# Layer 0's modulation on four column strips of TensorE, and its scale made before the gate's rows

## The chip, the cores and the metric

The program runs on one core of a Trainium2 chip. The metric is the device time of one execution, in microseconds, as the median of several executions; lower is better. The engines are TensorE (PE, with its weight loads shown as PEld), VectorE (DVE), ScalarE (ACT), GpSimd (POOL) and SyncE (SP), which only issues transfers here. Each has its own instruction stream, and the streams meet at semaphores.

## The reference

Two blocks follow each other: a layer of an RWKV-7 mixer and one of differential attention over 512 tokens and a context of 256, and then two layers of a hybrid attention. The change is in the start of the first block's layer 0, whose arithmetic is this:

```python
mod = jax.nn.silu(c) @ ada_w[i] + ada_b[i]
shift, scale, gate = jnp.split(mod[:, None, :], 3, axis=-1)
modc = jax.nn.silu(c_ctx) @ ada_w[i] + ada_b[i]
shift_c, scale_c, gate_c = jnp.split(modc, 3)
h = rms_norm(x, norm_g[i]) * (1.0 + scale) + shift
hc = rms_norm(xc, norm_g[i]) * (1.0 + scale_c) + shift_c
...
proj = h @ w_in
...
x = x + gate * y
```

The width is 1024, so `ada_w[i]` is 1024 by 3072: 12.6 MB for two vectors, c and c_ctx. `h` needs the shift and the scale; the gate is needed only after the mixer.

## The kernel before

`Mix` is the program's first stage. It holds x transposed, 8 tiles (k) of 128 channels by 768 tokens (256 of the context, 512 latent), and makes h from it in two parts, `hT`: a high half and a low half, so that a product in fp32 quality is three passes. The projections then take one weight tile `wa` after another, 128 output columns each, equally split into `wah` (ScalarE, `split_hi`, L239) and `wal` (GpSimd, `split_lo`, L244).

**Modulation** (`Modulation`, L508 on). The 3072 outputs are six rows c of 512: 0 and 1 are the shift, 2 and 3 the scale, 4 and 5 the gate. The weights of a row come in four chunks of 256 input channels by 512 outputs, 512 KB each, 24 in all (order L638 on: row after row). SP loads them into a ring `wm` of eight (`load`, L526); chunk i waits until chunk i − 8 has been used. TensorE (`pe_chunks`, L545) takes the two columns of silu(c), silu(c_ctx) as its stationary operand and streams 512 columns of weights, twice a chunk, into two PSUM partitions; each fp32 matmul shows as two records. When a row is done, ScalarE copies its 2 by 512 values out (`act_row`, L556), TensorE turns them to columns with four small products (`pe_turn`, L567), and VectorE adds the bias (`dve_out`, L577). After all six rows, `dve_end` (L583, L586) makes AB = (1 + scale) · g, with two operations on 128 by 16 values.

**Norm** (`Norm`). ScalarE squares each k (L393) into a ring of three rows; TensorE adds up over channels with a matrix of ones (`pe_sum`, L398), in two parts of 256 and 512 tokens; ScalarE and VectorE make the root (`act_root`, `dve_root`); VectorE multiplies x by it, 8 times (L444). ScalarE modulates each k with AB as scale and the shift as bias (`act_modulate`, L451) and copies the high half (L456). The low half is the difference (`low`, L423): even k on VectorE, odd k on GpSimd.

**First products** (`pe_first`, `products_pe`, L284 to L286). The first two projection tiles are multiplied k by k, in PSUM banks 0 to 3, each k as soon as its low half is there. Behind them comes the third tile, by `product_pe` (L259 to L261).

**Order.** It is written out by hand, one list for each engine. SP: 24 chunks, three tiles of `wa`, then, once all low halves are made (`finished`), lw2 and further tiles. TensorE: chunk i, sum i for i below 8, a turn after the first chunk of the following row; then the first products. ScalarE: x's transfers, silu, squares 0 to 3, row 0, squares 4 to 7, row 1, root, rows 2 to 5, high halves of the first two weight tiles, modulation, and the mix of the first products (evacuation L696, scaling by `omu` L706). VectorE: rows 0 and 1, root and eight multiplications, rows 2 to 5, AB, low halves, then `omu` (L1061 to L1063) and the mix (L716, L720). GpSimd: low halves of the weight tiles 0 and 1, the odd low halves of h, memsets, the low half of tile 2.

Layer 1's modulation is done later, in the scan stage, by the class `Tiled`: there a chunk's 512 outputs are four products of 128 columns on four strips of 32 columns of the array (`pe_row`, L612), so that a row comes out as 128 partitions by 128, is copied once (L618), and is turned by one product with the constant `sel`.

Of the kernel before, what the change touches and what calls it, by code (L numbers as in the profile page):

```python
# [47 lines left out]
def constants():  # L48
# [57 lines left out]
    "mod_mm mod_row mod_tr mod_out "  # L106
# [261 lines left out]
class Norm:  # L368
# [77 lines left out]
    def act_modulate(self, e):  # L446
        for k in range(9):
            if k < 8:
# [59 lines left out]
class Modulation:  # L508

    def __init__(self, K, layer, ring, mrow, order, place, turned):
        self.K, self.layer, self.ring, self.mrow, self.turned = K, layer, ring, mrow, turned
        self.n, self.order, self.place = ring.shape[1], order, place
# [4 lines left out]
        self.tr0 = K.count("mod_tr", 6) if turned else None  # L520
# [8 lines left out]
    def row(self, c):  # L529
        bank, p = self.place(c)  # L530
        return self.K.psum[p:p + 2, bank, :], self.mrow[p:p + 2, c % self.mrow.shape[1], :]

    def pe_chunks(self, e, chunks):

        K = self.K
        for i in chunks:
            c, kk = self.order[i]
            e.wait_ge(self.sem[i % self.n], self.in0[i % self.n] + 16 * (i // self.n + 1))
            if kk == 0 and c >= 2:
                e.wait_ge(K.s.mod_row, self.row0 + c - 1)  # L540
        for d in range(2):
            for i in chunks:
                c, kk = self.order[i]
                rows = self.ring[:, i % self.n, :, :].rearrange("p (a b) n -> p a (b n)", a=2)
                m = e.matmul(self.row(c)[0], K.s0[:, 2 * kk + d, :], rows[:, d, :], start=kk + d == 0,  # L545
                             stop=kk + d == 4)
                if d == 1:
                    m.then_inc(K.s.mod_mm, 1)

    def act_row(self, e, c):  # L550
        last = max(i for i, x in enumerate(self.order) if x[0] == c)
        e.wait_ge(self.K.s.mod_mm, self.mm0 + last + 1)
        if self.turned and c >= 2:
            e.wait_ge(self.K.s.mod_tr, self.tr0 + c - 1)
        src, dst = self.row(c)
        e.activation(dst, src, ACT.Copy).then_inc(self.K.s.mod_row, 1)  # L556

    def pe_turn(self, e, c, out=None):
        K = self.K
        e.wait_ge(K.s.mod_row, self.row0 + c + 1)  # L560
        if out is None:
            out = K.psum[:, 2 + c % 2, 0:8]
            if c >= 2:
                e.wait_ge(K.s.mod_out, self.out0 + c - 1)
        src, p = self.row(c)[1], self.place(c)[1]
        for m in range(4):
            i = e.matmul(out[:, 2 * m:2 * m + 2], src[:, 128 * m:128 * m + 128], K.ident[p:p + 2, p:p + 2], start=True,  # L567
                         stop=True)
        return i.then_inc(K.s.mod_tr, 1) if self.turned else i

    def dve_out(self, e, c, src=None):
        K = self.K
        ab = K.Q("ada_b", 24 * self.layer, 24).unsqueeze(2).to_broadcast([128, 24, 2])
        if src is None:
            src = K.psum[:, 2 + c % 2, 0:8]
            e.wait_ge(K.s.mod_tr, self.tr0 + c + 1)
# [3 lines left out]
    def dve_end(self, e):  # L580
        K, AB = self.K, self.K.AB[:, self.layer]
        e.wait_ge(K.s.mod_out, self.out0 + 6)
        e.tensor_scalar(AB, K.modc[:, self.layer, 8:16, :], 1.0, None, ALU.add).then_inc(K.s.mod_out, 1)  # L583
        g = K.Q("norm_g", 8 * self.layer, 8).unsqueeze(2).to_broadcast([128, 8, 2])
        e.wait_ge(K.s.mod_out, self.out0 + 7)
# [5 lines left out]

class Tiled(Modulation):


    def __init__(self, K, layer, ring, mrow):
        self.K, self.layer, self.ring, self.mrow, self.n = K, layer, ring, mrow, 4
        self.order = [divmod(i, 4) for i in range(24)]
        s = K.s
        self.sem = [s.mod_in0, s.mod_in1, s.mod_in2, s.mod_in3]
        self.in0 = [K.count(f"mod_in{i}", 16 * 6) for i in range(4)]  # L600
        self.mm0, self.row0, self.out0 = (K.count("mod_" + w, k) for w, k in (("mm", 24), ("row", 6), ("out", 8)))

    def pe_row(self, e, c, out):

        K = self.K
        for kk in range(4):
            i = 4 * c + kk
            e.wait_ge(self.sem[i % 4], self.in0[i % 4] + 16 * (i // 4 + 1))
            rows = self.ring[:, i % 4, :, :].rearrange("p (a b) n -> p a (b n)", a=2)
            for d in range(2):  # L610
                for t in range(4):
                    m = e.matmul(out[32 * t:32 * t + 2, :], K.s0[:, 2 * kk + d, :], rows[:, d, 128 * t:128 * t + 128],  # L612
                                 start=kk + d == 0, stop=kk + d == 4)
            m.then_inc(K.s.mod_mm, 1)
# [15 lines left out]
class Mix:  # L630


    def __init__(self, K, c):
# [3 lines left out]
        for gp in range(8):  # L637
# [4 lines left out]
        self.mod = Modulation(K, 0, K.sb(cx, "wm", [8, 8, 128]), K.sb(cx, "mrow0", [2, 512]),  # L642
                              [divmod(i, 4) for i in range(24)], lambda c: (c % 2, 0), True)
# [34 lines left out]
    def pe_first(self, e):  # L678

        products_pe(self.K, e, self.W, self.hT, [(n, a, b, 2 * n + j) for n in range(2) for j, (a, b) in  # L680
                                                 enumerate(self.cols)], lambda k: self.norm.wait_lo(e, k))
# [329 lines left out]
    def pe(self, e):  # L1011
# [3 lines left out]
        for i in range(24):  # L1015
            self.mod.pe_chunks(e, (i,))
# [4 lines left out]
        self.mod.pe_turn(e, 5)  # L1021
        self.pe_first(e)
        e.wait_ge(s.tables, 16)
# [3 lines left out]
    def act(self, e):  # L1027
# [5 lines left out]
        for c in range(6):  # L1033
            for k in ((0, 1, 2, 3), (4, 5, 6, 7), (), (), (), ())[c]:
# [7 lines left out]
        self.mod.ready(e)  # L1042
        self.norm.act_modulate(e)
# [64 lines left out]
class Scan:  # L1108
# [195 lines left out]
    def dve_prepare(self, e, u):  # L1304
        s, ps, w, i = self.K.s, self.K.psum, u % 3, self.pp_use[u]
        if self.turn(u) is not None:
            e.wait_ge(s.pp_mm, self.turn_use[u] + 1)
            self.mod.dve_out(e, self.turn(u), ps[:, 0, 0:8])
            if u == 12:
                self.mod.dve_end(e)  # L1310
# [1889 lines left out]
```

## Time and profile before

| | |
|---|---|
| median of 3 runs | 2482.3 us (2482.24 to 2487.16) |
| profiled execution: span from first to last instruction | 2478.5 us |
| profiled execution: its own device time | not given beside the span |
| TensorE busy | 2104.4 us, 85% |
| VectorE busy | 1324.7 us, 53% |
| ScalarE busy | 1121.2 us, 45% |
| GpSimd busy | 681.2 us, 27% |
| mean granted TensorE clock | 0.943 of full speed |

The span leaves out what lies around the instructions; the runs shown are 3.7 to 8.7 us above it. Busy time is a matter of the whole program; the change is in its first twentieth, so the order of time in that stretch says more than the shares.

### The profile page before, as it was taken

What the parts mean: (1) busy time and instruction counts of PE and PEld (TensorE: products, weight loads), DVE (VectorE), ACT (ScalarE), POOL (GpSimd) and SP (SyncE); (2) the same over time, 40 slices, a digit from 0 to 9 for tenths busy, and PEclk for the clock granted to TensorE, in tenths of its full rate; (3) what the DMA queues carried; (4) which work ended last, traced back from release to release, by engine and by line L of the source; (5) the groups of instructions that cost most, each with busy time, mean ns of one, the idle gap of its engine ahead of it and who ended that gap; (6) DMA issues with size and microseconds to landing.
All of it is one profiled execution on the core that took longest, in us unless ns stands there. A gap on an engine that the chain in (4) does not pass through costs nothing.

```text
span 2478.5 us, 56181 instructions
## 1 busy us (share of the span) xinstructions
PE 2104.4 (85%) x24288; PEld 1587.0 (64%) x24288; DVE 1324.7 (53%) x2204; ACT 1121.2 (45%) x1861; POOL 681.2 (27%) x407
## 2 busy tenths in 40 slices
PE   8799999368887888877979999987898888898888
PEld 2587777257766766765766666654666665666666
DVE  1357878623434454553266666572456752466742
ACT  2466766423333334333155454543355553455552
POOL 0234444210001011023232222223434332443432
PEclk9899999679999999998999999998999998999998
DMA  7115545463233222214221111112222211222111
GB/s 264 75 51 152 160 128 159 140 174 101 80 115 98 65 66 72 67 35 165 89 82 60 55 51 56 43 34 92 70 77 70 75 60 64 73 86 69 60 68 68
DMA packets 156150, 221.30 MB, mean 89 GB/s; under 512 B 84480, under 2 KB 109312, under 8 KB 155136
## 3 DMA queue, kind: packets, MB, share of 16 engines
q1 hardware_dynamic: 144800, 174.45, 22.3%
q0 software_dynamic: 9952, 40.11, 5.3%
q8 instruction: 192, 3.15, 0.5%
q10 hardware_dynamic: 1152, 3.15, 0.3%
q14 instruction: 54, 0.44, 0.1%
HBM read 164.98 MB, written 42.21 MB: 84 GB/s over the span
## 4 chain that ended last, share of the span: by engine, by line
PE 39%; DVE 12%; ACT 8%; issue 6%; POOL 2%; DMA 1%; DVEq 0%; ACTq 0%; POOLq 0%; SPq 0%
PE ps L259 6%; PE ps L261 6%; PE ps L260 6%; PE ps L2269 2%; PE ps L2806 2%; PE ps L2229 1%; PE ps L2783 1%; PE ps L1362 1%; DVE Y L1510 1%; ACT p L2289 1%; DVE pc L2872 1%; ACT wbh L239 1%; PE ps L398 1%; PE ps L1352 1%; POOL wbl L244 1%
## 5 line engine op out<-in xcount | busy, mean ns | idle before, releaser
L244 POOL TENSOR_TENSOR wbl<-wb,wbh 128x1024 fp32r<-128x1024 f32 x128 | 308.6, 2412 | 651.2 <-ACT wbh L239 647.3
L259 PE MATMUL ps<-hTh,wah 128*128 128x512 f32 (+1 forms) x512 | 180.9, 353 | 17.4 <-POOL wal L244 10.9
L1510 DVE COPY_PREDICATED Y<-rc,ps 128x512 f32<-128x512 int32 x120 | 85.2, 730 | 195.6 <-ACT DE L1474 133.9
L259 PE MATMUL ps<-hT2h,wbh 128*128 128x512 f32 x416 | 180.2, 433 | 10.7 <-POOL wbl L244 10.7
L260 PE MATMUL ps<-hTl,wah 128*128 128x512 f32 (+1 forms) x512 | 175.2, 342 | 0.0
L261 PE MATMUL ps<-hTh,wal 128*128 128x512 f32 (+1 forms) x512 | 175.1, 342 | 0.0
L259 PE MATMUL ps<-hT1h,wbh 128*128 128x512 f32 (+1 forms) x432 | 168.0, 389 | 3.1 <-POOL hT1l L2410 3.1
L239 ACT ACTIVATE wbh<-wb 128x1024 fp32r<-128x1024 f32 x128 | 134.6, 1052 | 69.6 <-PE ps L1948 43.4
L261 PE MATMUL ps<-hT2h,wbl 128*128 128x512 f32 x416 | 164.6, 396 | 0.0
L260 PE MATMUL ps<-hT2l,wbh 128*128 128x512 f32 x416 | 163.5, 393 | 0.0
L244 POOL TENSOR_TENSOR wal<-wa,wah 128x1024 fp32r<-128x1024 f32 x34 | 103.0, 3031 | 220.1 <-ACT wah L239 220.1
L346 POOL TENSOR_TENSOR ro<-ro 128x256 f32<-128x256 f32 (+1 forms) x12 | 11.9, 996 | 537.0 <-DVE ro L330 537.0
L261 PE MATMUL ps<-hT1h,wbl 128*128 128x512 f32 (+1 forms) x432 | 156.4, 362 | 0.0
L260 PE MATMUL ps<-hT1l,wbh 128*128 128x512 f32 (+1 forms) x432 | 156.1, 361 | 0.0
L259 PEld LDWEIGHTS ps<-hTh,wah 128*128 128x128 f32 x512 | 100.1, 195 | 42.0 <-issue 17.5
L1471 ACT ACTIVATE DE<-ps 128x512 f32<-128x512 f32 x96 | 57.2, 596 | 123.6 <-PE ps L1384 123.0
L1474 ACT ACTIVATE DE<-ps 128x512 f32<-128x512 f32 x96 | 57.3, 597 | 115.2 <-PE ps L1362 114.2
L260 PEld LDWEIGHTS ps<-hTl,wah 128*128 128x128 f32 x512 | 100.1, 195 | 11.0 <-issue 1.4
L261 PEld LDWEIGHTS ps<-hTh,wal 128*128 128x128 f32 x512 | 100.1, 195 | 10.7
L2289 ACT ACTIVATE p<-ps,st,rqa 128x768 f32<-128x768 f32 x64 | 63.5, 992 | 91.9 <-DVE st L2333 90.8
L259 PEld LDWEIGHTS ps<-hT2h,wbh 128*128 128x128 f32 x416 | 78.9, 190 | 39.1 <-POOL wbl L244 14.6
L259 PEld LDWEIGHTS ps<-hT1h,wbh 128*128 128x128 f32 x432 | 81.6, 189 | 28.0 <-issue 10.5
(403 smaller groups left out, 5388.0 us busy)
## 6 DMA issues: line engine op xcount, KB each, us to landing
wb<-in_w_in SPq DMA_DIRECT2D x56, 512.0 KB, 3.5
s_str_dram<-s POOLq DMA_DIRECT2D x48, 576.0 KB, 8.7
wm<-in_ada SPq DMA_DIRECT2D x48, 512.0 KB, 5.1
bkv<-s_str_dram SPq DMA_DIRECT2D x96, 192.0 KB, 3.0
wa<-in_rw_in SPq DMA_DIRECT2D x34, 512.0 KB, 3.7
wb<-in_da_in SPq DMA_DIRECT2D x32, 512.0 KB, 3.5
ARI<-s_str_dram SPq DMA_DIRECT2D x96, 128.0 KB, 3.2
wb<-in_w_out SPq DMA_DIRECT2D x16, 512.0 KB, 3.5
```

Of the source, the lines that this page charges most:

```text
L239: e.activation(self.hi[:, n % 2], self.raw[:, n % 3], ACT.Copy).then_inc(self.K.s.w_hi, 1)
L244: e.tensor_tensor(self.lo[:, n % 2], self.raw[:, n % 3], self.hi[:, n % 2].bitcast(F32), ALU.subtract).then_inc(self.K.s.w_lo, 1)
L259: e.matmul(z, wh[:, k, :], hi[:, k, a:b], start=k == 0, stop=False)
L260: e.matmul(z, wh[:, k, :], lo[:, k, a:b], start=False, stop=False)
L261: m = e.matmul(z, wl[:, k, :], hi[:, k, a:b], start=False, stop=k == 7)
L398: m = e.matmul(self.K.psum[:, self.banks[j], 0:b - a], self.K.ones, self.rows[k % self.n][:, a:b], start=k == 0, stop=k == 7)
L1471: e.activation(self.DE[:, u % 2, 1 - l % 2, :, 0:256], banks[:, :, 0:256], ACT.Copy).then_inc(a, 1)
L1474: e.activation(self.DE[:, u % 2, 1 - l % 2, :, 256:512], banks[:, :, 256:512], ACT.Copy).then_inc(a, 1)
L1510: e.copy_predicated(self.Y[:, l - 1], twice(self.mY[l - 1]), banks[:, :, 0:256]).then_inc(v, 1)
L2269: m = e.matmul(psum[:, 3, :], v[:, n, :], self.aT[b][:, n, :], start=n == 0, stop=n == 5)
L2289: e.activation(self.p[cc][z % 3][:, :], psum[:, 4 + 2 * cc:6 + 2 * cc, :].rearrange("p a n -> p (a n)")[:, 0:768], ACT.Exp, scale=self.rq[ ...
L2806: m = e.matmul(psum[64 * j:64 * j + 64, 6, q0:512], v[:, y, 64 * j:64 * j + 64], self.aT[(2 * P + j) % 3][:, y, q0:512], start=y == 0, sto ...
```

## The change

Layer 0 gets a class of its own, `Early`, with the same layout of a row as `Tiled`: a chunk is four products of 128 columns, twice, on four column strips, into 128 PSUM columns of banks 6 and 7, which VectorE clears at the start (`mod_zero`). A row is copied as 128 by 128 and turned by one product with `sel`. AB is made after four rows. The chunks of rows 4 and 5 are loaded behind the three projection tiles; TensorE takes them ahead of steps 4 and 6 of the first products, ScalarE copies the two rows ahead of its modulation 6 and of the last high half, and their turns and bias sums come after the first products, ahead of `omu` on VectorE. `Tiled` keeps its work; it only shares code.

```diff
+    def pe_chunk(self, e, i, out):
+
+        c, kk = self.order[i]
+        e.wait_ge(self.sem[i % self.n], self.in0[i % self.n] + 16 * (i // self.n + 1))
+        rows = self.ring[:, i % self.n, :, :].rearrange("p (a b) n -> p a (b n)", a=2)
+        for d in range(2):
+            for t in range(4):
+                m = e.matmul(out[32 * t:32 * t + 2, :], self.K.s0[:, 2 * kk + d, :], rows[:, d, 128 * t:128 * t + 128],
+                             start=kk + d == 0, stop=kk + d == 4)
+        m.then_inc(self.K.s.mod_mm, 1)
...
+class Early(Modulation):
...
+    def acc(self, c):
+        return self.K.psum[:, 6 + c % 2, 0:128]
+
+    def place(self, c):
+
+        return self.K.psum[:, (2 if c < 4 else 4) + c % 2, 0:8]
+
+    def pe_part(self, e, i):
+        c, kk = self.order[i]
+        if kk == 0:
+            if c == 0:
+                e.wait_ge(self.K.s.mod_zero, 1)
+            if c >= 2:
+                e.wait_ge(self.K.s.mod_row, self.row0 + c - 1)
+        self.pe_chunk(e, i, self.acc(c))
...
+    def pe_turn(self, e, c):
         K = self.K
         e.wait_ge(K.s.mod_row, self.row0 + c + 1)
...
+        if c in (2, 3):
+            e.wait_ge(K.s.mod_out, self.out0 + c - 1)
+        e.matmul(self.place(c), self.mrow[:, c % 2, :], K.C("sel"), start=True, stop=True).then_inc(K.s.mod_tr, 1)
...
     def pe_first(self, e):
 
+        def ready(k):
+            if k in (4, 6):
+                for i in range(8 + 2 * k, 12 + 2 * k):
+                    self.mod.pe_part(e, i)
+            self.norm.wait_lo(e, k)
...
     def sp(self, e):
         K = self.K
-        for i in range(24):
+        for i in range(16):
             self.mod.load(e, i)
         for n in range(3):
             self.W.load(e, n)
+        for i in range(16, 24):
+            self.mod.load(e, i)
         self.norm.finished(e)
...
-        for i in range(24):
-            self.mod.pe_chunks(e, (i,))
+        for i in range(16):
+            self.mod.pe_part(e, i)
             if i < 8:
                 self.norm.pe_sum(e, i)
             if i % 4 == 0 and i:
                 self.mod.pe_turn(e, i // 4 - 1)
-        self.mod.pe_turn(e, 5)
+        self.mod.pe_turn(e, 3)
         self.pe_first(e)
+        for c in (4, 5):
+            self.mod.pe_turn(e, c)
...
-        for c in range(6):
-            for k in ((0, 1, 2, 3), (4, 5, 6, 7), (), (), (), ())[c]:
+        for c in range(4):
+            for k in ((0, 1, 2, 3), (4, 5, 6, 7), (), ())[c]:
...
-        self.mod.ready(e)
-        self.norm.act_modulate(e)
+        self.mod.scaled(e)
+        self.norm.act_modulate(e, {6: lambda: self.mod.act_row(e, 4), 8: lambda: self.mod.act_row(e, 5)})
...
+        e.memset(K.psum[:, 6:8, 0:128], 0.0).then_inc(s.mod_zero, 1)
         e.wait_ge(s.par, 16)
-        for c in range(6):
-            self.mod.dve_out(e, c)
+        for c in range(4):
+            self.mod.dve_row(e, c)
             if c == 1:
                 self.norm.dve_root(e)
-        self.mod.dve_end(e)
+        self.mod.dve_end(e, 4)
         for k in range(0, 8, 2):
             self.norm.low(e, k)
+        for c in (4, 5):
+            self.mod.dve_row(e, c)
         self.norm.finished(e)
```

## Rows read from the trace of the kernel before

**Rows 1.** The page, busy us (share of the span) and instructions of each engine.

```profile
PE 2104.4 (85%) x24288; PEld 1587.0 (64%) x24288; DVE 1324.7 (53%) x2204; ACT 1121.2 (45%) x1861; POOL 681.2 (27%) x407
```

**Rows 2.** Order of time, 15 to 43 us: start, us, engine, line, out<-in, count [idle before].

```profile
15.00 2.10 PE L398 MATMUL ps<-row,con 128*128 128x256 f32 x4 [2.52 <-ACT row L393]
...
20.94 0.84 ACT L393 ACTIVATE row<-xT 128x768 f32<-128x768 f32 x1 [1.43 <-DMA xT<-in_x]
...
24.73 1.88 PE L545 MATMUL ps<-wm,s 128*2 128x512 f32 x4
...
26.54 1.56 PE L398 MATMUL ps<-row,con 128*128 128x256 f32 x4
...
28.02 1.88 PE L545 MATMUL ps<-wm,s 128*2 128x512 f32 x4
...
28.45 0.08 PEld L545 LDWEIGHTS ps<-wm,s 128*2 128x2 f32 x1 [0.34 <-issue]
...
42.28 1.28 ACT L202 ACT_TABLE_LOAD   x1 [0.89 <-PE ps L398]
```

**Rows 3.** Order of time, 48 to 112 us: root, AB, first products and what follows.

```profile
48.72 7.04 DVE L444 TENSOR_TENSOR xT<-xT,R 128x768 f32<-128x768 f32 x8
...
75.74 4.64 POOL L244 TENSOR_TENSOR wal<-wa,wah 128x1024 fp32r<-128x1024 f32 x2 [75.31 <-ACT wah L239]
...
75.86 0.17 DVE L577 TENSOR_TENSOR modc<-ps,par 128x8 f32<-128x8 f32 x1 [6.80 <-PE ps L567]
...
80.45 2.50 ACT L451 ACTIVATE xT<-xT,modc,AB 128x256 f32<-128x256 f32 x4 [3.84 <-DVE AB L586]
...
84.82 0.55 PE L284 MATMUL ps<-hTh,wah 128*128 128x256 f32 x1 [9.00 <-DVE hTl L423]
...
98.08 1.06 DVE L1061 TENSOR_SCALAR omu<-par 128x26 f32<-128x26 f32 x1 [1.81 <-POOL hTl L423]
...
104.33 0.96 DVE L716 TENSOR_TENSOR ss<-pad 128x769 f32<-128x769 f32 x1 [5.16 <-ACT pad L696]
...
111.07 0.55 PE L259 MATMUL ps<-hTh,wah 128*128 128x256 f32 x1 [6.43 <-issue]
```

**Rows 4.** Order of time in the scan stage, one row of the later modulation.

```profile
531.06 1.93 PE L612 MATMUL ps<-wm,s 128*2 128x128 f32 x64 [0.60 <-DVE BK L1323]
...
532.91 0.42 PEld L1352 LDWEIGHTS ps<-con,DE 128*128 128x128 f32 x4 [0.22 <-issue]
```

**Rows 5.** Windows: span, busy PE, PEld, DVE, ACT, POOL; PEclk, DMA, GB/s. A matmul.

```profile
15.87:19.29 3.42, 3.42 (x5) 0.34 (x4) 0.00 (x0) 1.47 (x2) 0.00 (x0) 0.50 1.03 407
...
84.80:90.90 6.10, 6.08 (x19) 5.23 (x20) 0.96 (x1) 6.10 (x11) 3.19 (x2) 0.50 0.00 0
...
200.20:203.61 3.41, 1.32 (x11) 1.33 (x12) 3.12 (x2) 2.29 (x4) 3.05 (x2) 1.00 1.00 270
...
203.61:207.00 3.39, 3.39 (x18) 3.29 (x17) 3.39 (x3) 0.23 (x1) 2.21 (x2) 0.50 1.00 245
...
202.28 0.39 PE L259 MATMUL ps<-hTh,wah 128*128 128x256 f32 x1 [2.50 <-POOL wal L244]
```

**Rows 6.** Order of time, GpSimd's low half of a tile beside VectorE's sum.

```profile
108.62 2.35 POOL L244 TENSOR_TENSOR wal<-wa,wah 128x1024 fp32r<-128x1024 f32 x1 [9.34 <-ACT wah L239]
...
109.34 2.46 DVE L716 TENSOR_TENSOR ss<-pad 128x769 f32<-128x769 f32 x1 [2.86 <-ACT pad L696]
```

**Rows 7.** Order of time within the first products.

```profile
91.31 1.30 ACT L451 ACTIVATE xT<-xT,modc,AB 128x256 f32<-128x256 f32 x2
...
93.42 1.85 POOL L423 TENSOR_TENSOR hTl<-xT,hTh 128x768 fp32r<-128x768 f32 x1 [2.02 <-ACT hTh L456]
...
96.08 0.28 PE L284 MATMUL ps<-hTh,wah 128*128 128x256 f32 x1
```

**Rows 8.** Transfers of wm (until 90 us) and of wa (until 130 us): us to landing.

```profile
DMA to landing us min/median/max: 3.3/4.6/17.0
...
DMA to landing us min/median/max: 3.4/6.0/8.0
```

More of the change, by code:

```diff
@@ L444, in dve_root, with act_modulate @@
             e.tensor_tensor(self.x[:, k, :], self.x[:, k, :], self.R[:, :], ALU.mult).then_inc(self.mul, 1)
-    def act_modulate(self, e):
+    def act_modulate(self, e, beside):
         for k in range(9):
+            if k in beside:
+                beside[k]()
             if k < 8:
@@ L508, with __init__ @@
 class Modulation:
-    def __init__(self, K, layer, ring, mrow, order, place, turned):
-        self.K, self.layer, self.ring, self.mrow, self.turned = K, layer, ring, mrow, turned
-        self.n, self.order, self.place = ring.shape[1], order, place
+    def __init__(self, K, layer, ring, mrow):
+        self.K, self.layer, self.ring, self.mrow = K, layer, ring, mrow
+        self.n = ring.shape[1]
+        self.order = [divmod(i, 4) for i in range(24)]
         s = K.s
@@ L527, in load @@
             "p a (b n) -> p (a b) n", b=4)).then_inc(self.sem[i % self.n], 16)
[L529 to L540, printed above, removed]
-        for d in range(2):
[L542 to L569, printed above, removed]
@@ L572, in dve_out, with dve_end @@
+    def dve_out(self, e, c, src):
         K = self.K
         ab = K.Q("ada_b", 24 * self.layer, 24).unsqueeze(2).to_broadcast([128, 24, 2])
-        if src is None:
-            src = K.psum[:, 2 + c % 2, 0:8]
-            e.wait_ge(K.s.mod_tr, self.tr0 + c + 1)
         e.tensor_tensor(K.modc[:, self.layer, 4 * c:4 * c + 4, :], src.rearrange("p (m s) -> p m s", s=2),
                         ab[:, 4 * c:4 * c + 4, :], ALU.add).then_inc(K.s.mod_out, 1)
-    def dve_end(self, e):
+    def dve_end(self, e, rows):
@@ L581, in dve_end @@
         K, AB = self.K, self.K.AB[:, self.layer]
[L582 removed]
+        e.wait_ge(K.s.mod_out, self.out0 + rows)
         e.tensor_scalar(AB, K.modc[:, self.layer, 8:16, :], 1.0, None, ALU.add).then_inc(K.s.mod_out, 1)
         g = K.Q("norm_g", 8 * self.layer, 8).unsqueeze(2).to_broadcast([128, 8, 2])
[L585 removed]
+        e.wait_ge(K.s.mod_out, self.out0 + rows + 1)
         e.tensor_tensor(AB, AB, g, ALU.mult).then_inc(K.s.mod_out, 1)
@@ L589, in ready, with __init__, act_row, dve_row @@
         e.wait_ge(self.K.s.mod_out, self.out0 + 8)
+class Early(Modulation):
+    def __init__(self, K, ring, mrow):
+        super().__init__(K, 0, ring, mrow)
+        self.tr0 = K.count("mod_tr", 6)
+    def acc(self, c):
[10 more added lines that the diff above has]
+        self.pe_chunk(e, i, self.acc(c))
+    def act_row(self, e, c):
+        e.wait_ge(self.K.s.mod_mm, self.mm0 + 4 * c + 4)
+        if c >= 2:
+            e.wait_ge(self.K.s.mod_tr, self.tr0 + c - 1)
+        e.activation(self.mrow[:, c % 2, :], self.acc(c), ACT.Copy).then_inc(self.K.s.mod_row, 1)
+    def pe_turn(self, e, c):
+        K = self.K
+        e.wait_ge(K.s.mod_row, self.row0 + c + 1)
+        if c in (2, 3):
+            e.wait_ge(K.s.mod_out, self.out0 + c - 1)
+        e.matmul(self.place(c), self.mrow[:, c % 2, :], K.C("sel"), start=True, stop=True).then_inc(K.s.mod_tr, 1)
+    def dve_row(self, e, c):
+        e.wait_ge(self.K.s.mod_tr, self.tr0 + c + 1)
+        self.dve_out(e, c, self.place(c))
+    def scaled(self, e):
+        e.wait_ge(self.K.s.mod_out, self.out0 + 6)
@@ L592 @@
 class Tiled(Modulation):
     def __init__(self, K, layer, ring, mrow):
[L596 to L601, printed above, removed]
-    def pe_row(self, e, c, out):
[L605 to L614, printed above, removed]
+        super().__init__(K, layer, ring, mrow)
@@ L616, in act_row @@
+    def pe_row(self, e, c, out):
+        for i in range(4 * c, 4 * c + 4):
+            self.pe_chunk(e, i, out)
     def act_row(self, e, c, src):
@@ L641, in __init__ @@
         self.x = K.sb(cx, "xT0", [8, NT])
-        self.mod = Modulation(K, 0, K.sb(cx, "wm", [8, 8, 128]), K.sb(cx, "mrow0", [2, 512]),
-                              [divmod(i, 4) for i in range(24)], lambda c: (c % 2, 0), True)
+        self.mod = Early(K, K.sb(cx, "wm", [8, 8, 128]), K.sb(cx, "mrow0", [2, 128]))
         A = lambda k, s: K.AB[:, 0, k, s:s + 1]
```

8 lines of the change are left out of this document (3 added, 5 removed).

## The prediction

> **What bounds the kernel now.** I read the page's busy shares first [rows 1]: TensorE is busy for 85% of the span. That is an average over the program, and the change touches only its first 105 us and the place where they hand over, so I went on to the order of time in that stretch. In [rows 2] the modulation and the sums of squares share TensorE. One step of chunk and sum is 28.02 − 24.73 = 3.29 us: 1.81 for the chunk (24.73 to 26.54) and 1.48 for the sum. From 20 us on TensorE has no gap up to the eighth and last sum, on whose end ScalarE's table load for the root starts, at 42.28. In [rows 3] VectorE's last of eight multiplications by the root ends at 48.72 + 7.04 = 55.76, and then everything waits for rows 3 to 5 of the modulation: ScalarE, waiting for AB, modulates from 80.45, and TensorE's first product starts at 84.82 after 9.00 us of idleness. From there TensorE is the bound. Its first products end at 111.07 − 6.43 = 104.64; the 6.43 us of idleness behind them end with the third tile's low half, made from 108.62 on [rows 6]. At full clock one of the eight steps takes (104.64 − 96.08) / 4 = 2.1 us [rows 7]. The chain to be shortened is: last sum, root, eight multiplications, AB, first product.
>
> **Part 1, the chunks.** The same form runs in the scan stage [rows 4]: a row of four chunks, 64 records, goes from 531.06 to the next weight load's start at 532.91, that is 1.85 us, or 0.46 a chunk, against 1.81. The price of changing between the narrow and the full shape is not shown cleanly. Before, a chunk's four records follow each other by 28.45 − 28.02 = 0.43 us, so it costs 1.81 − 1.72 = 0.09 beyond them, and after the scan's row the next weight load waited 0.22 us. From below a change costs nothing more than is in these pitches; from above I take the length of one record, 0.27 us, for each of 20 changes (16 among the sums, 4 among the products), 5.4 us. I take 0.05 per chunk, because the sums' neighbours in [rows 2] show 0.09: a chunk is 0.52 and a step 2.0 us. The Trainium skill (TensorEngine Tiling (Array Packing), Key Properties) says that changing the tiling mode drains TensorE. If the drain were the whole record, the sum would be 2467.6 us; the 0.22 us of [rows 4] holds at most a short one.
>
> Now the inputs bind first. The first sum waits for the first square until 15.00, and the fourth square waits for x until 20.94 [rows 2]. x comes by ScalarE's queue, side by side with SP's first eight chunks, and the change leaves both alone, so these two times stay. The clock: it is granted at 1.2 GHz from 15.87 to 19.29, with TensorE busy all the time [rows 5], and at 2.4 behind that: the records of a chunk follow each other in 0.43 us [rows 2] for 512 columns, half of what they take at 1.2. With less work in the first chunk I take 1.2 for all of 15.0 to 19.3: first sum 2.6 us (two records each of 256 and 512 columns, at full clock 3 × 0.43 = 1.3, twice that), chunk 0.9 (twice 0.46), and the second sum from 18.5, with 0.8 us of it at half clock, ends at 20.4. Then six steps of 2.0 and one turn, which I put at 0.3: the last sum ends at 20.4 + 12.0 + 0.3 = 32.7, instead of 42.28. (The fourth square is ready at 21.8 and its sum starts at 22.9; the later four run from 23.3 in 0.84 each, ahead of their sums.) Root and multiplications start 9.6 us earlier. The memset of two banks costs nothing: VectorE has no other work before the first weights have landed.
>
> **Part 2, AB from four rows.** Root to first multiplication is 48.72 − 42.28 = 6.44, so the multiplications start at 39.1 and alone end at 46.2. But ScalarE's two splits of the first projection tiles now come right behind row 3: the last sum at 32.7, then ScalarE's root, which must be over before VectorE's 6.44 are (I put it at 3.5 us), row 2 and its turn at 36.6, three chunks, row 3 at 38.3, splits 38.4 to 40.4. So GpSimd's two low halves, 4.64 us in all [rows 3], fall among the multiplications. In [rows 6] VectorE's sum, which takes 0.96 alone [rows 3], takes 2.46 beside such a low half, and ends at 111.80, 0.83 us after it: it stood until the low half was done. So the multiplications end at 46.2 + 4.6 = 50.8. Without that it would be 46.2; both ends stay for the range. The Trainium skill (SBUF — State Buffer) has this as an exclusive lock between a VectorE operation with two SBUF inputs and a GpSimd one; the rows agree.
>
> Rows 2 and 3 then cost VectorE 0.2 each (0.17 alone), and AB two short operations. Before, the two took 4.4 us, from 75.86 + 0.17 to 80.45, beside GpSimd's low halves; these are now over at 45, so 0.2 each. AB is finished at 51.6, ScalarE starts 28.8 us earlier, and the first product is at 84.82 − 28.8 = 56.0. What hides the rest: the chunks 12 to 15 are loaded when chunks 4 to 7 are done; the last is issued near 31.5 and lands 3.3 to 4.6 us later (at worst 17.0, [rows 8]): 48.5 at worst, still before 50.8. SP issues the three projection tiles behind it, without a wait; they land 3.4 to 8.0 us later, by 40, just as they are split. The eight gate chunks come behind these and have until 67.
>
> **Part 3, the gate among the products.** Count from the first product, before at 84.82 with its end at +19.8. TensorE reaches step 4 at +11.3 (96.08) [rows 7]. Row 4 costs 1.9 there and 0.1 for the change: +13.3. ScalarE's row 4 stands ahead of its modulation 6, which began at +6.5 and so now waits until +13.7. Its high half of 5 is queued behind: +14.9 to 15.7; GpSimd's low half 5, 1.85 us, at +17.6. TensorE has done step 4 at +15.4 and stalls 2.2 us. Step 5 ends at +19.7, row 5 at +21.8, step 6 at +23.9. ScalarE's row 5 stands ahead of the last high half, which ends at +23.0, and low half 7 at +24.9: a stall of 1.1. Step 7 ends at +27.1, or +27.2 with the modelled end of the last record. In place of 19.8: 7.4 us lost, 4.1 work and 3.3 stalls.
>
> **Part 4, behind the products.** VectorE's rows 4 and 5 wait for turns that TensorE issues after all products, and the two omu operations are queued behind them. Before, these ran under the products at 98.08. Turns, two rows and two omu: 0.2 + 0.25 + 0.2 + 0.3, so VectorE's sum and ScalarE's scaled copies, which began at 104.33, begin 1.3 us later against the end of the products. Low half 7 ends 2.2 us before the products' end where it was 6.4 before, and SP holds lw2 and tiles 3 to 5 until then: the tiles landed within 8.0 us of issue [rows 8], so tile 3 near +32; it is split at +34.3. That is hidden with 2 us to spare; with that cover gone, the loss is what it is later.
>
> **Sum.** 28.8 − 7.4 − 1.3 = 20.1 us. Against the profiled span of 2478.5 that is 2458.4; the page gives no other time of that execution, and the median shown lies 3.8 above the span, so 2482.3 − 20.1 = 2462.2.
>
> **The clock inside the products.** The granted clock is 0.50 from 84.80 to 90.90, and I keep those 3 us: TensorE will have been idle for 17 us. The same group, [rows 5], also shows an idle time of 2.50 us, with 1.32 us of work in 3.41, behind which the clock was 0.50 for 3.4 us. My stalls are 2.2 and 1.1. None falls, or both fall: 0 to 3.4 us. I take 0, as the stalls are shorter, and leave the other end in the range.
>
> **Rivals.** (a) *Low halves and multiplications don't collide* (tiles landing late, or an order in which they miss): 46.2 in place of 50.8, 2457.6 us. For it: nothing but luck; against it [rows 6]. 8%. (b) *The narrow work costs more*: changes of shape at 0.27, clock up one stretch late (+1.7), one or two falls at the stalls: 3 to 9 us lost, 2465 to 2471. For it the 2.50 us row, and the skill's rule named in part 1. 18%. (c) *The early AB isn't early*, because rows 2 and 3 wait for weights: by the worst landing it costs nothing; it would have to be 40 us late. 1%, 2482. (d) *Slower.* TensorE's clock stays at 1.2 GHz through both stretches, as the thin chunks leave it less to do: eight steps of 4.0 instead of 2.0 put the last sum at 48, 15 us later; the products lose another 14 and the rows 4. Loss 33, so 2495. It turns the sign once 40 us of TensorE's work between 15 and 85 run at half clock, each costing half a microsecond. Against it: in [rows 5] TensorE, busy throughout, had its full clock back behind 19.29, and the sums with their full shape are still 1.5 of each 2.0 us. 3%.
>
> **How the numbers follow.** My forecast has 70%. A measurement of this kernel tells 0.2%, 5 us, from no change. Faster by more: forecast, (a), (b), 0.96; within: 0.01; slower: 0.03. The range 2456 to 2470 takes in (a) and most of (b).
>
> **What would show it.** Chunks of 0.5 us before the sums; last sum at 32 to 33; multiplications spread over 11 to 12 us with two low halves of 2.4 to 3.3 between; AB at 51 to 52; first product at 55 to 57; two idle times before the steps 5 and 7; the last product of the first tiles near 83; VectorE's omu behind it; the next product near 91 instead of 111.07. It is wrong if the last sum ends after 36, if AB is behind 56 us, if the products take over 31 us, or if the gain at 111 us is given back later.

## The result, and the profile after

The changed kernel takes 2466.9 us in the median of its five executions (2460.8 to 2470.4), the kernel before 2482.2 beside it. The ratio is 0.9929, with a 95% interval of 0.9910 to 0.9948. Executions scatter by more than I had seen from three of them. Over everything measured in this study, b_again among it, the kernel before has 64 executions, from 2473.4 to 2493.1 with a mean of 2483.3 (standard deviation 4.6); the changed one has 15, mean 2464.0 (3.9). That is 19.3 us faster, give or take 2.3 (95%), where 20.1 were forecast.

These are lines of the page of the kernel after: its span, its busy shares (the line that answers to [rows 1]) and the queue that brings the engines' instructions:

```profile
span 2465.9 us, 56685 instructions
...
PE 2071.1 (84%) x24540; PEld 1585.2 (64%) x24540; DVE 1325.5 (54%) x2205; ACT 1119.8 (45%) x1861; POOL 681.7 (28%) x407
...
q8 instruction: 194, 3.18, 0.5%
```

VectorE, ScalarE and GpSimd are as busy as before; TensorE has 33 us less to do. Next, the order of time up to the first products, the columns as in [rows 2] and [rows 3]:

```profile
14.58 2.93 PE L398 MATMUL ps<-row,con 128*128 128x256 f32 x4 [4.98 <-ACT row L393]
17.44 1.03 PE L536 MATMUL ps<-wm,s 128*2 128x128 f32 x16
...
24.25 0.62 PE L536 MATMUL ps<-wm,s 128*2 128x128 f32 x16
...
24.80 1.56 PE L398 MATMUL ps<-row,con 128*128 128x256 f32 x4
...
28.45 0.62 PE L536 MATMUL ps<-wm,s 128*2 128x128 f32 x16
...
30.48 0.62 PE L536 MATMUL ps<-wm,s 128*2 128x128 f32 x16
...
32.62 1.28 ACT L202 ACT_TABLE_LOAD   x1 [1.17 <-PE ps L398]
...
38.43 11.33 DVE L444 TENSOR_TENSOR xT<-xT,R 128x768 f32<-128x768 f32 x8
...
39.82 5.65 POOL L244 TENSOR_TENSOR wal<-wa,wah 128x1024 fp32r<-128x1024 f32 x2 [39.39 <-ACT wah L239]
...
49.68 0.22 DVE L543 TENSOR_TENSOR modc<-ps,par 128x8 f32<-128x8 f32 x2
49.94 0.17 DVE L550 TENSOR_SCALAR AB<-modc 128x16 f32<-128x16 f32 x1
50.15 0.17 DVE L553 TENSOR_TENSOR AB<-AB,par 128x16 f32<-128x16 f32 x1
...
54.73 0.55 PE L284 MATMUL ps<-hTh,wah 128*128 128x256 f32 x1 [15.84 <-DVE hTl L423]
```

The first sum comes 0.4 us sooner than before and now takes 2.9 us. That is the pace of half clock: later sums take 1.56, and the chunk behind it takes 1.03 us where a later one takes 0.62. The granted clock that the window view shows there (columns as in [rows 5]) is 1.00 all the same, and does not fit these lengths:

```profile
15.90:19.30 3.40, 3.40 (x21) 1.22 (x21) 0.00 (x0) 1.69 (x2) 0.00 (x0) 1.00 1.03 403
```

So "half clock" for this stretch is read from the lengths and not from the granted clock. At 24.25 a chunk begins, at 24.80 its sum: 0.55 us, and a step without a turn, 28.45 to 30.48, is 2.03. The last sum ends at 32.6. The multiplications take 11.33 us where they took 7.04, and two low halves lie within them that take 5.65 us from start to end instead of 4.64. AB's two operations are 0.17 us each, and the first product comes at 54.73 instead of 84.82.

The first products and what follows them, which answers to the rest of [rows 3] and to [rows 7]:

```profile
65.69 1.93 PE L536 MATMUL ps<-wm,s 128*2 128x128 f32 x64
...
67.68 0.28 ACT L586 ACTIVATE mrow<-ps 128x128 f32<-128x128 f32 x1 [6.36 <-PE ps L536]
...
71.83 0.39 PE L284 MATMUL ps<-hTh,wah 128*128 128x256 f32 x1 [1.91 <-POOL hTl L423]
...
74.11 1.16 PE L536 MATMUL ps<-wm,s 128*2 128x128 f32 x35
...
79.07 0.39 PE L284 MATMUL ps<-hTh,wah 128*128 128x256 f32 x1 [0.73 <-POOL hTl L423]
...
81.27 0.51 PE L593 MATMUL ps<-con,mrow 128*128 128x8 f32 x4
81.59 0.39 DVE L543 TENSOR_TENSOR modc<-ps,par 128x8 f32<-128x8 f32 x2 [8.79 <-PE ps L593]
81.90 0.18 DVE L1071 TENSOR_SCALAR omu<-par 128x26 f32<-128x26 f32 x1
...
82.19 1.12 ACT L709 ACTIVATE tl<-pad,omu 128x256 f32<-128x256 f32 x2 [1.16 <-DVE omu L1072]
...
88.95 0.55 PE L259 MATMUL ps<-hTh,wah 128*128 128x256 f32 x1 [7.17 <-issue]
```

Row 4's 64 records stand between steps 3 and 4 and row 5's between 5 and 6, 1.9 us each. ScalarE's copy of row 4 had waited 6.36 us for it; TensorE then stops for 1.91 us before step 5, and for 0.73 before step 7, both for GpSimd's low half. The bias sums and omu come behind all of it, at 81.59 and 81.90, and ScalarE's scaled copy waits 1.16 us for omu. The third tile's product is at 88.95, 22.1 us ahead of the kernel before.

**Where it went then.** I laid the two traces over each other from the end, matmul by matmul: after the third tile both kernels issue the same ones. The lead is how much sooner a matmul starts than the same one in the first profile of the kernel before; its place is given by the time there. In this pair of profiles the lead is 22.1 us at the third tile, 21.6 at 200 us, 21.1 at 507, but 10.2 at 1150, and 12.6 at the end. Ten microseconds seem to be given back within the scan stage, which the change doesn't touch. That was the first question for the experiments. The second was what each part is worth.

### The profile page after: what moved, and what is told of

It is laid out like the page before. It is cut to its first block, busy times and chain, and to the rows that moved or that the text cites. A ratio compares the mean times of both kernels' runs of the same rounds, so it can differ in the third digit from the quotient of the medians.

```text
span 2465.9 us, 56685 instructions
## 1 busy us (share of the span) xinstructions
PE 2071.1 (84%) x24540; PEld 1585.2 (64%) x24540; DVE 1325.5 (54%) x2205; ACT 1119.8 (45%) x1861; POOL 681.7 (28%) x407
## 4 chain that ended last, share of the span: by engine, by line
PE 40%; DVE 12%; ACT 8%; issue 6%; POOL 2%; DMA 1%; DVEq 0%; ACTq 0%; POOLq 0%; SPq 0%
PE ps L259 6%; PE ps L261 6%; PE ps L260 6%; PE ps L2279 2%; PE ps L2816 2%; PE ps L2239 1%; PE ps L2793 1%; PE ps L1372 1%; ACT p L2299 1%; PE ps L398 1%; DVE Y L1520 1%; ACT wbh L239 1%; PE ps L1362 1%; DVE pc L2882 1%; DVE Rc L352 1%
## 5 line engine op out<-in xcount | busy, mean ns | idle before, releaser
L259 PE MATMUL ps<-hTh,wah 128*128 128x512 f32 (+1 forms) x512 | 180.5, 353 | 17.8 <-POOL wal L244 10.7
```

Of the source, the lines that this page charges most:

```text
L259: e.matmul(z, wh[:, k, :], hi[:, k, a:b], start=k == 0, stop=False)
```

## The experiments

### Is the give-back the change's?

TensorE's stops in the scan stage gave a reason to suspect it. Here is one of them, before and after, in the order of time of the scan stage (columns as in [rows 2]). First the kernel before:

```profile
634.93 0.56 PE L1384 MATMUL ps<-Y,DE 64*64 64x64 f32 x18 [0.60 <-DVE Y L1510]
...
636.14 0.45 PE L1384 MATMUL ps<-Y,DE 64*64 64x64 f32 x14 [0.66 <-issue]
```

and the kernel after:

```profile
615.25 0.57 PE L1394 MATMUL ps<-Y,DE 64*64 64x64 f32 x22 [0.60 <-DVE Y L1520]
...
617.71 0.39 PE L1394 MATMUL ps<-Y,DE 64*64 64x64 f32 x10 [1.88 <-issue]
```

A group of equal matmuls stops in its middle, with nothing to wait for ("issue"). In the trace a transfer of 16 KB on the instruction queue begins at 633.66 before and at 615.33 after. TensorE goes on 2.48 and 2.38 us behind that. It costs 0.66 us before, where TensorE's wait for VectorE (0.60 us, up to 634.93) fell into the same 2.48 us, and 1.88 after, where the transfer began only when that wait was over. The changed code had moved these places by four matmul records. So theory P is that the place of the code decides what is given back. Rival C is that it is chance.

**b_again.** The kernel before as it is.

> The kernel before, unchanged, profiled a second time. Where the first two profiles are laid over each other from TensorE's third projection tile on, the changed kernel is 21.6 us ahead there and 23.2 at 214 us, and has lost 10 us of it by 1050 us, nearly all within the scan stage. Theory P (place of the code): that loss goes with the place of TensorE's instructions, so this profile lies within 2 us of the first one of this kernel all through the scan stage. Rival C (chance): executions of one kernel scatter by as much in the scan stage, so this profile drifts from the first by 5 us or more there.

Its lead over the first profile goes from +3.5 us (at 800) to −7.8 (at 1300). P would have it within 2 us in the scan stage, C off by 5 or more. It is off by up to 4.0 there, between the two; from 720 to 1150 it moves by 6.2. P is in doubt.

**a_again.** The changed kernel as it is.

> The changed kernel, unchanged, profiled a second time. Theory P: against the first profile of the kernel before it is again 21 to 24 us ahead at 200 us and 10 to 13 us ahead at 1050 us, with TensorE's stops in the middle of a group of equal matmuls at the same places. Rival C: the lead at 1050 us differs from the first profile's by 5 us or more.

The lead is 21.5 us at 200, and 23.6 at 1040 where the first profile had 11.2; it is 21.9 at the end. P fails: the same code, and nothing is given back.

**a_plus8.** Eight instructions more for TensorE.

```diff
         self.mod.pe_turn(e, 3)
+        for _ in range(2):
+            e.matmul(K.psum[:, 7, 256:264], K.ident, K.C("sel"), start=True, stop=True)
```

> The changed kernel with two more fp32 matmuls of 8 columns (8 instructions for TensorE) in its idle time before the first products. The change had added 252 matmul records, which with their weight loads are 504 instructions, 8 short of twice 256, and TensorE's stops in the scan stage have moved by 4 matmuls. Theory P: with 8 more the stops are where they were before, the scan stage gives nothing back, the lead at 1050 us is 18 to 23 us and the median near 2459 (2456 to 2462). Rival C, and rival S (the scan stage is slower because it starts under another clock or DMA load): no change against the changed kernel, 2464 to 2469, lead at 1050 us 10 to 13 us.

The median is 2466.2 (2459.4 to 2469.0, 6 executions), no different from the changed kernel; the lead is 22.0 at 200, 21.5 at 1040 and 17.8 at the end. The lead is what P asked for, but a_again has it without the eight instructions, and the median that P asked for, 2459, did not come. The 10 to 13 us at 1050 that C and S had here did not come either; a fixed loss of the changed code, as S has it, is out by a_again too.

**b_minus8.** Eight instructions fewer in the kernel before.

```diff
-        for m in range(4):
+        for m in range(2 if self.turned and c == 5 else 4):
```

> The kernel before with two of the four small turning matmuls of row 5 left out (8 instructions for TensorE less), so 256 channels of layer 0's gate are wrong; the start is shorter by under 0.5 us. Theory P: TensorE's stops are now where the changed kernel has them, and the scan stage is about 10 us longer than before: median 2490 (2487 to 2494). Rivals C and S: as before, 2482 within its scatter, with the scan stage as long as before.

The median is 2482.9 (12 executions), where P asked for 2487 to 2494; the ratio to the kernel before is 1.0012 (0.9993 to 1.0031). The one profile has a scan stage 7 us longer than the first, as P would have it, but the executions don't bear it out. P has failed in a_again and in the medians of both tests. This profile also showed something at its start: it is 3.0 us ahead at the first product and 4.0 at the third tile. In order of time:

```profile
74.92 0.18 DVE L583 TENSOR_SCALAR AB<-modc 128x16 f32<-128x16 f32 x1
75.06 4.64 POOL L244 TENSOR_TENSOR wal<-wa,wah 128x1024 fp32r<-128x1024 f32 x2 [74.63 <-ACT wah L239]
75.14 2.30 DVE L586 TENSOR_TENSOR AB<-AB,par 128x16 f32<-128x16 f32 x1
...
81.84 0.55 PE L284 MATMUL ps<-hTh,wah 128*128 128x256 f32 x1 [7.15 <-DVE hTl L423]
```

AB's first operation began 0.14 us before GpSimd's low half and took 0.18 us, and only the second stood behind it; in [rows 3] GpSimd was first, and AB's two operations took 4.4 us together. So in the kernel before, too, AB's end hung on who came first, by a few tenths of a microsecond.

**a_third.** The changed kernel once more, beside gate_early (below).

> The changed kernel, unchanged, a third profile and five rounds beside gate_early. Theory C (chance scatter in the scan stage): its lead over the first profile of the kernel before is again 21 to 23 us at 200 us, and anything from 10 to 26 at 1050; its median is 2463 to 2467, 8 to 12 us above gate_early's.

The median is 2463.5 (2456.9 to 2469.0), the lead 22.0 at 200, 21.9 at 1040 and 16.6 at the end, as C says. The distance to gate_early is 16.7 us, though, and not 8 to 12; more on that below.

The stretches' lengths, from twelve profiles laid over each other at the same matmuls, say it most plainly (us; the columns give the stretch by the times of the first profile of the kernel before):

| profile | 200 to 507 | scan stage, 507 to 1150 | 1150 to the end |
|---|---|---|---|
| kernel before | 305.1 | 643.0 | 1324.5 |
| b_again | 305.0 | 646.7 | 1330.9 |
| b_minus8 | 306.2 | 650.2 | 1322.1 |
| kernel after | 305.6 | 653.8 | 1322.2 |
| a_again | 305.3 | 639.0 | 1327.8 |
| a_third | 305.2 | 646.6 | 1326.3 |
| a_plus8 | 305.0 | 643.6 | 1328.2 |
| the five below | 304.4 to 306.4 | 639.2 to 650.8 | 1322.5 to 1328.1 |

The longest scan stage is the first profile's of the changed kernel, the shortest its second's. The ten microseconds are the scatter of one pair. A give-back of 2 or 3 us on average is not ruled out: the lead is 21.5 to 22.0 at 200 us, the means differ by 19.3, give or take 2.3.

### What is each part worth?

**tiles_only.** The chunks on strips, and everything else as before: 24 chunks ahead of the tiles and of the first products, AB after six rows.

```diff
-            if k in (4, 6):
-                for i in range(8 + 2 * k, 12 + 2 * k):
-                    self.mod.pe_part(e, i)
...
-        for i in range(16):
+        for i in range(24):
...
-        self.mod.dve_end(e, 4)
+        self.mod.dve_end(e, 6)
```

> Part 1 alone: the chunks on four column strips, but all six rows, AB after the sixth, and the projection tiles loaded behind all 24 chunks, as in the kernel before. Theory F (the forecast's steps: the early AB is worth its price): the gate's rows ahead of AB delay it, the first product comes later than the changed kernel's 54.7 us, at 58 or later, and the median lies above the changed kernel's. Rival G (the gate is cheaper ahead of AB than among the products): with 0.5 us a chunk the gate's rows are done while VectorE still multiplies, the tiles land at about 47 us and so the two low halves no longer meet the multiplications (7.0 us instead of 11.3); AB at 47 to 48, first product at 54 to 56, no stalls behind it, third tile's first product at 80 to 83 instead of 89, median 2457 to 2461 where the changed kernel has 2465.

The median is 2460.4 (2448.8 to 2465.8, 4 executions), the ratio 0.9900 (0.9873 to 0.9926). In order of time:

```profile
38.13 7.04 DVE L444 TENSOR_TENSOR xT<-xT,R 128x768 f32<-128x768 f32 x8
...
39.91 0.62 PE L536 MATMUL ps<-wm,s 128*2 128x128 f32 x16 [1.01 <-DMA wm<-in_ada]
...
48.04 1.03 PE L536 MATMUL ps<-wm,s 128*2 128x128 f32 x16 [0.27 <-DMA wm<-in_ada]
...
50.30 0.17 DVE L553 TENSOR_TENSOR AB<-AB,par 128x16 f32<-128x16 f32 x1
50.44 4.65 POOL L244 TENSOR_TENSOR wal<-wa,wah 128x1024 fp32r<-128x1024 f32 x2 [50.01 <-ACT wah L239]
...
56.05 0.55 PE L284 MATMUL ps<-hTh,wah 128*128 128x256 f32 x1 [6.20 <-DVE hTl L423]
```

The multiplications take 7.04 us, as G says. But AB is as late as in the changed kernel, at 50.47: the chunks of rows 4 and 5 wait for their transfers (six times, 0.17 to 1.01 us), the last until 48.04, and G had put AB at 47 to 48. The low halves are then in the way of the first product, which comes at 56.05, 1.3 us later than in the changed kernel. No gate work stands behind it, and the lead at the third tile is 30.0 us, against 21.4 to 22.5 in three profiles of the changed kernel. So part 2, which was to let AB come sooner, costs 7.9 us up to the third tile beside part 1 alone. Some 0.9 of it is the clock: TensorE was granted half clock for 3.4 us of the products, against 5.2 in the changed kernel. Theory F is refuted in its own terms: the first product came a little late, as it said, but before 58, and the third tile came earlier and not later. The device time can't tell the two kernels apart: the mean of these four executions is 5.1 us below that of the changed kernel's 15, give or take more than that.

**order_only.** The other part alone, with the wide chunks.

```diff
-                              [divmod(i, 4) for i in range(24)], lambda c: (c % 2, 0), True)
+                              [divmod(i, 4) for i in range(24)], lambda c: (6 + c % 2, 0), True)
...
+        def ready(k):
+            if k in (4, 6):
+                for i in range(8 + 2 * k, 12 + 2 * k):
+                    self.mod.pe_chunks(e, (i,))
+            self.norm.wait_lo(e, k)
```

> Part 2 alone: AB after four rows, the gate's rows among the first products and the new order of loads, but chunks of 512 columns in two partitions as before (rows in banks 6 and 7). Theory F would have the gain of the changed kernel from both parts. Rival G: the last sum stays at 42.2 us, row 3 ends near 58, AB at 61 to 65, first product at 66 to 69 instead of 84.8, but the gate's rows cost 6.9 us each among the products, which take 36 us or more instead of 19.8: third tile's first product at 109 to 113 against 111.1, median within 3 us of the kernel before.

The median is 2487.4 (10 executions), the ratio 1.0019 (1.0001 to 1.0037). The first product is at 69.69, 15.1 us ahead, and the third tile at 117.52, 6.4 us behind: from the first product to the last turn it is 40.7 us (to 117.52 − 7.17), where the kernel before had 19.8 without turns, and omu comes last. I had put the first product at 66 to 69 and the third tile at 109 to 113; they are 0.7 and 4.5 us later than that, and no run shows why. Alone, the new order loses.

**split_later.** GpSimd's low halves of the first two tiles behind AB.

```diff
     def pool(self, e):
         s = self.K.s
+        self.mod.scaled(e)
         self.W.split_lo(e, 0)
```

> The changed kernel with GpSimd's low halves of the first two tiles made only when AB is ready. Theory L (VectorE's multiplications stand while GpSimd makes a low half): multiplications 7.0 us instead of 11.3, AB at 46 instead of 50.3, but the first product now waits for the second low half, near 51.5 instead of 54.7: about 3 us earlier, third tile at 86 instead of 89. Rival: without such a collision the multiplications keep 11.3 us, and the first product is late by the low halves, at 55 or later.

```profile
39.07 7.04 DVE L444 TENSOR_TENSOR xT<-xT,R 128x768 f32<-128x768 f32 x8
...
46.50 0.17 DVE L553 TENSOR_TENSOR AB<-AB,par 128x16 f32<-128x16 f32 x1
...
46.76 4.65 POOL L244 TENSOR_TENSOR wal<-wa,wah 128x1024 fp32r<-128x1024 f32 x2 [46.33 <-DVE AB L553]
...
52.37 0.55 PE L284 MATMUL ps<-hTh,wah 128*128 128x256 f32 x1 [12.85 <-DVE hTl L423]
```

7.04 us, and AB at 46.67; the low halves take 4.65 between them. The first product is at 52.37, 2.4 us earlier than in the changed kernel, 3 when the last sum's 0.6 us of delay in this execution is taken off. So the multiplications' other 4.3 us were the low halves; the rival, 11.3 us without them, is out. At the third tile the lead is 24.4. The median is 2463.3 from 4 executions, too few to see two microseconds.

**gate_behind.** The gate's chunks in the idle time behind the first products.

```diff
-            if k in (4, 6):
-                for i in range(8 + 2 * k, 12 + 2 * k):
-                    self.mod.pe_part(e, i)
...
         self.pe_first(e)
-        for c in (4, 5):
-            self.mod.pe_turn(e, c)
+        for i in range(16, 24):
+            self.mod.pe_part(e, i)
...
             yield from self.pe_product(e, 2 + 4 * gp + z)
+            if gp == 0 and z == 0:
+                for c in (4, 5):
+                    self.mod.pe_turn(e, c)
```

> The changed kernel with the gate's eight chunks behind the first products, in the 7.2 us in which TensorE waits for the third tile, ScalarE's rows 4 and 5 behind its mix of the two products, their turns behind the third tile's product, and VectorE's bias sums behind its own mix. Forecast's step 3 and 4: the gate among the products costs 4 us of work and 3 of stalls, and omu behind the turns 1. So the first products take 19.7 us instead of 26.7, and the third tile's first product is at 80 to 82 instead of 89; median 7 to 8 us below the changed kernel's, 2457. Rival: if the third tile's product is held by something else (landing of tiles or of lw2), it stays at 85 or later.

```profile
74.03 3.68 PE L536 MATMUL ps<-wm,s 128*2 128x128 f32 x128
...
80.53 0.55 PE L259 MATMUL ps<-hTh,wah 128*128 128x256 f32 x1 [2.83 <-issue]
```

The two gate rows are 128 records in 3.68 us while ScalarE and VectorE mix; the idle time behind them is 2.83 us where it was 7.17. The third tile is at 80.53, 8.4 us earlier than in the changed kernel. From the first product to the third tile it is 25.7 us where the changed kernel has 34.2, so the gate among the products and omu behind it had cost 8.5; the forecast had 7.4 + 1.3. The median is 2458.7 (2452.5 to 2460.0, 6 executions), the ratio 0.9894 (0.9876 to 0.9911).

**gate_early.** The kernel gate_behind with, besides, the first two tiles split before the root, so that the low halves meet nothing.

```diff
-        for i in range(16):
+        for i in range(12):
             self.mod.load(e, i)
-        for n in range(3):
+        for n in range(2):
             self.W.load(e, n)
+        for i in range(12, 16):
+            self.mod.load(e, i)
+        self.W.load(e, 2)
...
+            if c == 1:
+                self.W.split_hi(e, 0)
+                self.W.split_hi(e, 1)
             self.mod.act_row(e, c)
```

> The kernel gate_behind with the first two projection tiles loaded behind chunk 11 instead of chunk 15, and ScalarE's high halves of them made between its last square and row 1. Theory L with the forecast's step 2: GpSimd's low halves run from 29 to 34 us, before VectorE's root, so the eight multiplications take 7.0 us, AB is ready at 46, the first product comes at 50 to 51 with nothing to wait for on GpSimd, and the third tile's first product at 76 to 77 instead of 80.5: 4 us less than gate_behind, median 2453 to 2456. Rival: the two tiles delay the chunks 12 to 15, row 3 ends after 46 and AB with it; then the third tile is at 79 or later.

```profile
31.32 4.68 POOL L244 TENSOR_TENSOR wal<-wa,wah 128x1024 fp32r<-128x1024 f32 x2 [30.89 <-ACT wah L239]
...
33.59 1.28 ACT L202 ACT_TABLE_LOAD   x1 [0.92 <-PE ps L398]
...
39.41 7.04 DVE L444 TENSOR_TENSOR xT<-xT,R 128x768 f32<-128x768 f32 x8
...
46.84 0.17 DVE L553 TENSOR_TENSOR AB<-AB,par 128x16 f32<-128x16 f32 x1
...
51.42 0.55 PE L284 MATMUL ps<-hTh,wah 128*128 128x256 f32 x1 [11.57 <-DVE hTl L423]
```

The low halves run from 31.32 to 36.0, the multiplications take 7.04 us, AB is at 47.0, the first product at 51.42 and the third tile at 76.40. The sums end 1.0 us later than in the first profile of the changed kernel, as did row 0 already (23.88 against 22.90), so that is not the tiles'. The median is **2446.8** (2445.3 to 2453.2, 5 executions), the ratio 0.9853 (0.9834 to 0.9872); the changed kernel had 2463.5 beside it. This beats both kernels. Its lead is 35.9 us at 200, and the kernel before had 2486.2 beside it, 39.4 more.

The median is 6 us below the range that I had given, 2453 to 2456. The clock accounts for part of it. The third tile is 12.6 us ahead of the changed kernel's, but at 200 us the distance is 14.3: from its third tile on the changed kernel was granted half clock up to 94.1 us, gate_early full clock (1.00 from 76.4 to 94). I had counted only up to the third tile. Against gate_behind, which was at half clock from the third tile to 83.7 us, the distance is 4.1 us there and 5.5 at 200, while each one's ratio to the kernel before beside it puts them 10 us apart; the rest stays open. The two had the same 2.8 us of idle time ahead of the third tile, so whether the clock falls there is not settled by that alone.

## Why the prediction was right

**The sum.** Forecast were 20.1 us and 2462, with 2456 to 2470 as the range. Measured are 21.4 to 22.5 at the third tile in three profiles, and 19.3 between the means of all executions. In the forecast's own terms, the first profile has 30.1 us gained at the first product (forecast 28.8) and 8.0 lost from there to the third tile (7.4 + 1.3). So the mechanism held, each sum of terms came out better by one microsecond or so, and that 19.3 lies nearer to 20.1 than the traces' 22 is luck. The difference between the traces and the executions is within the scatter: the first profile of the kernel before, which the lead is counted from, is not its quickest up to there (b_again is 0.5 us ahead of it). The first median alone, 2466.9, would lie in the range of rival (b), 2465 to 2471; the traces and the mean of 15, 2464.0, speak for the forecast.

**Part 1.** Forecast: chunk 0.52, step 2.0, first sum at 15.00 and 2.6 long, last sum 32.7. Measured: 0.55, 2.03, 14.58 and 2.9, 32.6. Both changes of shape are in the 0.55 us, of which 0.46 is the row's rate in the scan stage, so they cost some 0.05 each at most, and not the 0.27 that I took as the upper bound. The Trainium skill (TensorEngine Tiling (Array Packing), Key Properties) says that changing the tiling mode drains TensorE. By this trace such a drain would cost 0.05 us at most here.

**Part 2.** Forecast: the low halves fall among the multiplications and add their 4.6 us, AB at 51.6, first product at 56.0. Measured: 4.3 us, AB at 50.32, first product at 54.73 (54.22 and 54.50 in the other two). They take turns as said; split_later and gate_early show it by taking the collision away. What I sized too high is the rest: multiplications from 38.43 instead of 39.1, two short operations and two rows 0.17 to 0.22 each with almost nothing between. The multiplications' start has a cause in the traces. I carried over 6.44 us from the last sum to them, and it is 5.81 now. Here is what VectorE's root stood behind, first in the kernel before, then in the kernel after:

```profile
45.08 0.17 DVE L577 TENSOR_TENSOR modc<-ps,par 128x8 f32<-128x8 f32 x1 [12.43 <-PE ps L567]
```

```profile
34.86 0.42 DVE L335 SCALAR_TENSOR_TENSOR row<-ps,R 128x256 f32<-128x256 f32 x1 [1.20 <-ACT R L435]
```

Before, VectorE waited for row 1's turn on TensorE, 2.8 us behind the last sum. That turn now comes sooner, and VectorE waits only for ScalarE, until 2.24 us behind the last sum. The Trainium skill (SBUF — State Buffer, SBUF: two separate sides) states an exclusive lock between a VectorE operation with two SBUF inputs and a GpSimd one that reads SBUF: the later one waits for the whole instruction of the earlier. The runs agree: 11.33 us with the two low halves among the multiplications, 7.04 without.

**Part 3.** Forecast, counted from the first product: row 4 from +11.3, stall 2.2, row 5 at +19.7, stall 1.1, end +27.2. Measured: +11.0, 1.91, +19.4, 0.73, and the turns behind the last product at +26.5. TensorE was at half clock for 5.2 us instead of the 6.1 of [rows 5], as this window of the kernel after shows (columns as there). That is worth 0.4 us, and row 4 is early by 0.3:

```profile
54.70:59.90 5.20, 5.17 (x17) 4.52 (x18) 0.96 (x1) 5.20 (x10) 2.28 (x2) 0.50 0.01 2
60.00:65.60 5.60, 5.60 (x32) 4.67 (x31) 0.96 (x1) 1.32 (x2) 1.31 (x1) 1.00 0.01 3
```

On the clock at the stalls I took none falling. In the first and third profiles none fell; in a_again one did, as this window view shows (columns as in [rows 5]):

```profile
66.00:71.70 5.70, 3.79 (x45) 2.90 (x38) 0.70 (x1) 4.13 (x7) 1.81 (x1) 1.00 0.00 0
71.70:75.10 3.40, 3.40 (x33) 2.23 (x35) 0.25 (x1) 0.00 (x0) 0.00 (x0) 0.60 0.00 0
```

These are 3.4 us mostly at half clock behind a stretch with 1.9 us of idle time; the other profiles had the same idle time and kept the full clock. In that execution the third tile is 35.5 us behind the first product, in the first profile 34.2. So one fall was real, in one of three profiles, and it cost 1.2 us; the 3.4 of two falls, my upper end, were not seen.

**Part 4.** Forecast 1.3 us; ScalarE's wait for omu was 1.16. The transfers behind the low halves stayed hidden.

**The rivals.** (a), no collision, (c), rows 2 and 3 late, and (d), slower, did not happen. Of (b)'s three parts one did, the fallen clock, in a_again. What I did not ask is what part 2 is worth beside part 1. I compared with a kernel whose rows cost 7.9 us each on the way to AB, as these two starts in its trace show (columns as in [rows 2]):

```profile
52.91 7.03 PE L545 MATMUL ps<-wm,s 128*2 128x512 f32 x16
...
60.85 7.03 PE L545 MATMUL ps<-wm,s 128*2 128x512 f32 x16
```

By part 1 a row costs 2. With that, the gate's 4 us ahead of AB lie beside VectorE's multiplications, up to the landing of the last chunk, and the price among the products, 7.4 us by my own sum, is not paid. The numbers were all there; the second comparison was not made.

## What to carry to other kernels

When a change has two parts, and the first makes cheap what the second moves out of the way, price the second against the kernel that has only the first: here the second cost 7.9 of the 30 us that the first had gained at the third tile. Put moved work where its engine is idle anyway, not just off the path that it was on. And where an engine stands idle early, do the work there that would later lock out a neighbour: two low halves moved ahead of the root were worth 4 us at the third tile.

## What the runs showed that I had not expected

One execution of the same kernel has a scan stage up to 15 us longer than another (639.0 and 653.8), which is as much as the change gains; one pair of profiles can't tell where a gain of this size goes. Part of that stage's time seems to be TensorE waiting for its code. Against the shortest time seen at each matmul in six profiles, there are 21 to 28 stops of over 0.4 us in the scan stage, 19 to 27 us in sum, and 14 or more in each profile end 2.2 to 2.7 us behind the start of a 16 KB transfer on the instruction queue. Such transfers start 132 times in the stage, one in 4.9 us, so by my estimate chance alone would put a tenth of the stops there. The sums are 19.3 and 24.3 for the kernel before, 24.0 for b_minus8, 26.7 and 23.6 for the changed one, 20.3 for a_plus8. The longest goes with the longest stage, but 23.6 goes with the shortest, so they don't explain the scatter alone; what else does stays open.
